# A decoder trunk step on one core: conditioning weights by input rows among the input tiles, the last expert's rows added by selection products, expert pieces held behind the gathers

## The chip, the cores and the metric

The kernel runs on one core of a Trainium2 chip. The metric is the device time of one execution in microseconds; the time before is the median of three runs. Engines are named as in the profile: PE (TensorE), DVE (VectorE), ACT (ScalarE), POOL (GpSimd) and SP (SyncE, which here only issues DMAs).

## The reference, cut to what matters

There are 512 prompt tokens and 8 sample tokens of width 1024, one layer. In words and shortened code:

```python
mod = silu(c) @ ada_w + ada_b                 # (9, 6144): sh1, sc1, g1, sh2, sc2, g2
h = rms_norm(x, norm1_g) * (1 + sc1) + sh1
z = h @ w_in                                  # 1792 columns = 14 tiles of 128
o = concat(pool(z), conformer_conv(z), rglru(z))
x = x + g1 * (o @ w_out)
h = rms_norm(x, norm2_g) * (1 + sc2) + sh2
x = x + g2 * moe(h)                           # top 4 of 32 experts, clamped SwiGLU
y = rms_norm(x, final_g)
```

Each expert has three 1024x1024 float32 matrices (gate, up, down), so the experts alone are 402 MB of weights. Each token's four expert rows are multiplied by its softmax weights and summed, with the down bias.

## The kernel before, in words

Semaphores and the order on each engine's instruction stream are written out by hand; each engine runs its own list in order, and a wait at the head of a list holds everything behind it.

**First part (0 to 208 us).** Weights arrive as pieces of 1 MB in eight slots of `raw`, loaded by SP in the order of the list `USE`; a load into a slot waits until PE has counted the former piece there in `chunk_used`. The first 2048 columns of `ada_w` come as eight pieces `ada`, each 128 input rows by 2048 columns. The other 4096 columns come as sixteen pieces `mod`, each 512 input rows by 512 columns; two pieces make one block of 512 columns, which `ada_block` multiplies into a PSUM bank, ACT or DVE (`ada_rows`, `scale_rows`) copies out, and POOL sends to `mod_d` in DRAM with four small DMAs. `w_in` comes as seven pieces `in`, each two tiles of 128 columns; `w_out` as four pieces `out`. For `in` and `out` the float32 product is made of three faster ones, so each such piece is split by `hi` (ACT) and `lo` (mostly DVE; POOL for the last two of `out`) into a high and a low part. PE works through `z_tiles(0)` to `z_tiles(6)`, with `old_states` (turning the loaded states) after the first, the two depthwise convolutions `convolve` after the third, and `gates`, `channel_sums`, two of the eight `ada_block` calls and `pool_mix` between the later ones; the last six `ada_block` calls follow behind `gates(3)`. `old_states` waits for all of the loads of `load_late`: the states, the block-diagonal weights, and eight loads of `ng2` (norm2_g). DVE has the recurrence: `before_root`, `after_root` (with the scan) and `lru_out` for each of four channel groups, and the splits of the mixer's output into `oT` high and low.

**Output projection and routing (208 to 285 us).** `project_out(t)` for four token tiles, `project_samples`, the second norm, the router, then index tables on DVE. POOL gathers the first two blocks of rows of `h2_d` by index (`xrow`), and PE turns them.

**Experts (285 to 1277 us).** 384 pieces of 1 MB in 18 buffers, `fetch(n)`: the first 3 early, up to n = 14 when the output projection is done, up to 17 when the router is done, and then one for each buffer that PE gives back (`m_used`). POOL scatters each block's output rows to `y_d` by index.

**Tail (1277 to 1333 us).** The last block is copied out and scattered, SP waits for all of the scatters and fetches each token's four rows back (`yrow`), tile by tile. PE adds the biases (`bias_sums`: weights by expert times `bdn`) and BY_PE of the four rows by products with diagonal matrices; DVE adds the others (`combine`), ACT squares, DVE scales (`finish`), SP stores. The samples come first.

Of the kernel before, what the change touches and what calls it, by code (L numbers as in the profile page):

```python
# [14 lines left out]
P = 128  # L15
# [12 lines left out]
BY_PE = (0, 2, 2, 3, 3)  # L28
# [11 lines left out]
USE = ([("ada", i) for i in range(ADA_A)] + [("in", i) for i in range(4)] + [("mod", i) for i in range(4)]  # L40
       + [("in", i) for i in range(4, WIN)] + [("mod", i) for i in range(4, ADA_B)] + [("out", i) for i in range(WOUT)])
# [54 lines left out]
def turns_before(s):  # L96
# [5 lines left out]
PRM_LOADS, LATE_LOADS, BC_LOADS = 15, 19, 3  # L102
X2_SLOTS = (5, 6, 7, 1)

EARLY, MIDDLE = 3, 15
# [5 lines left out]
SLOT = ([0, 1, 2, 3, 4, 5, 6, 7] + [0, 1, 2, 3] + [2, 5, 6, 7] + [4, 0, 1]  # L111
        + [3, 5, 6, 7, 2, 4, 0, 1, 5, 6, 7, 1] + [3, 2, 4, 0])
LOADS = [("mod", i) for i in range(13)] + [("out", 0), ("mod", 13), ("mod", 14), ("out", 1), ("out", 2), ("mod", 15), ("out", 3)]
# [6 lines left out]
def trunk_program(nc, x_prompt, x_sample, state_pool, state_conv, state_lru_conv, state_lru_h, c_prompt, c_sample,  # L120
# [8 lines left out]
    def place(start, *items):  # L129
# [25 lines left out]
    A0 = XC  # L155

# [21 lines left out]
    (bd_pool, bd_a, bd_x, modst, ng2, sT_conv, sT_pool, sT_lru, sT_h, h_tail, rc16,  # L178
     head, win_s), B1 = place(
        B0, ("bd_pool", [P, 2, P], F32), ("bd_a", [P, 4, P], F32), ("bd_x", [P, 4, P], F32), ("modst", [P, 2, P], F32), ("ng2", [P, 2, P], F32),  # L180
        ("sT_conv", [P, 2, NB * CB], F32), ("sT_pool", [P, 2, NB * PB], F32), ("sT_lru", [P, 4, NB * LB], F32),
        ("sT_h", [P, 4, NB], F32), ("h_tail", [P, 4, NB + 1], F32), ("rc16", [P, 2, 16], F32),
# [45 lines left out]
    (x2e, g2b, fgb, bdn, g2s, WT, diag), T0 = place(  # L228
        6 * CH * 4, ("x2e", [P, TT, D], F32), ("g2b", [P, D], F32), ("fgb", [P, D], F32), ("bdn", [E, D], F32),
        ("g2s", [NB, D], F32), ("WT", [E, TT, P], F32), ("diag", [P, TT, max(BY_PE), P], F32))  # L230
    (acc, out_t, sq_e), T1 = place(0, ("acc", [P, 2, D], F32), ("out_t", [P, TT, D], F32), ("sq_e", [P, D], F32))
    (yrow_a,), G1 = place(A0, ("yrow_a", [P, 2, K, D], F32))
    (_, yrow_b), G2 = place(N0, ("xrow_pad", [P, 2, D], F32), ("yrow_b", [P, 3, K, D], F32))
    assert G2 <= M2
    TAIL = (TT - 1,) + tuple(range(TT - 1))
    yrow = (yrow_b[:, 0, :, :], yrow_a[:, 0, :, :], yrow_a[:, 1, :, :], yrow_b[:, 1, :, :], yrow_b[:, 2, :, :])
    assert T0 <= 12 * CH * 4 and T1 <= 6 * CH * 4 and G1 <= W0
# [8 lines left out]
    with ctx:  # L246
# [100 lines left out]

        def hi_slot(c):
            return w_hi[:, split_no(c) % R_HI, :]

        def mod_bank(n):

            return bk[2 + n] if n < 2 else bk[n % 2]
# [71 lines left out]
        def _(sp):  # L425
# [47 lines left out]
            for i, w in enumerate(WIN_ORDER):  # L473
                load(C_IN[i], win[:, :, 256 * w:256 * w + 256])
                if i == 3:
                    late_loads()
# [1636 lines left out]
```

## Time and profile before

| | us |
|---|---|
| median of three runs (1330.03 to 1334.34) | 1331.99 |
| the profiled execution | 1334.82 |
| its span, first to last instruction | 1333.0 |
| PE / DVE / ACT / POOL busy | 1251.9 / 284.1 / 193.0 / 118.8 |
| first input tile done to last input tile done | 52.7 to 161.5 |
| first product of the output projection | 198.4 |
| first turn of gathered rows | 284.8 |
| last product of the last expert | 1277.1 |

A row of a timeline or of the chain gives the start, the duration and the work. In the timelines, what stands in brackets is the idle time of the engine before it and what ended that. A product in float32 is recorded as two matmul instructions. PEclk is TensorE's granted clock as a share of 2.4 GHz: 1.00 is 2.4 GHz and 0.50 is 1.2 GHz.

### The profile page before, as it was taken

How to read it: one execution, taken by the hardware profiler on the slowest of the kernel's cores; microseconds unless marked ns; L12 is line 12 of the kernel's file. 1: busy time of each engine (PE TensorE's matmuls, PEld its weight loads, DVE VectorE, ACT ScalarE, POOL GpSimd, SP SyncE). 2: the span in 40 equal slices, each digit the busy share in tenths (PEclk: the TensorE clock that was granted, in tenths of full speed). 3: DMA queues.
4: the chain of work that ended last, by engine and by line, in shares of the span. 5: the costliest groups of instructions: out<-in, count | busy, mean ns of one | idle time of the engine just before them, and what ended most of it. 6: DMA issues, size and time to landing. Idle time of an engine off the chain costs nothing.

```text
span 1333.0 us, 18761 instructions
## 1 busy us (share of the span) xinstructions
PE 1251.9 (94%) x7974; PEld 551.4 (41%) x7974; DVE 284.1 (21%) x562; ACT 193.0 (14%) x331; POOL 118.8 (9%) x178
## 2 busy tenths in 40 slices
PE   5889979959999999999999999999999999999976
PEld 2758847723333333333333333333333333333322
DVE  2643874673010000010000000001010010001027
ACT  3515251210000000000000000000001001000021
POOL 2011042010100000000001000000000001000000
PEclk9989979959999999999999999999999999999978
DMA  9647278399999999999999999999999999999973
GB/s 362 188 130 254 95 280 272 152 398 386 359 422 421 420 421 422 409 408 410 417 410 420 421 415 420 421 420 394 415 422 419 422 421 421 421 422 421 421 293 151
DMA packets 92004, 486.42 MB, mean 365 GB/s; under 512 B 13649, under 2 KB 21852, under 8 KB 41206
## 3 DMA queue, kind: packets, MB, share of 16 engines
q1 hardware_dynamic: 82451, 462.04, 86.3%
q0 software_dynamic: 8608, 20.82, 4.2%
q10 hardware_dynamic: 859, 2.32, 0.4%
q8 instruction: 65, 1.06, 0.3%
q14 instruction: 21, 0.17, 0.0%
HBM read 470.26 MB, written 18.04 MB: 366 GB/s over the span
## 4 chain that ended last, share of the span: by engine, by line
PE 81%; DMA 8%; DVE 5%; SPq 3%; ACT 1%; issue 1%; POOL 1%; ACTq 0%; DVEq 0%; POOLq 0%
PE psum L1941 61%; DMA raw<-in_moe_w_down 4%; PE psum L1593 4%; PE psum L1588 2%; PE psum L1589 2%; PE psum L1590 2%; SPq L518 2%; PE psum L1931 2%; PE psum L1760 1%; DMA cvs<-in_conv_dw 1%; PE psum L1656 1%; PE psum L2062 1%; DMA raw<-in_ada_w 1%; PE psum L1935 1%; POOL w_lo L687 1%
## 5 line engine op out<-in xcount | busy, mean ns | idle before, releaser
L1941 PE MATMUL psum<-raw,aT 128*64 128x512 f32 (+1 forms) x1728 | 301.2, 533 | 5.1 <-DMA raw<-in_moe_w_down 5.0
L1941 PE MATMUL psum<-raw,xb 128*64 128x512 f32 (+1 forms) x1920 | 304.6, 514 | 0.0
L1941 PE MATMUL psum<-raw,xa 128*64 128x512 f32 x1280 | 283.5, 595 | 0.0
L1514 DVE TENSOR_SCALAR act_t<-psum 128x512 f32<-128x512 f32 (+1 forms) x46 | 28.4, 642 | 874.7 <-PE psum L1941 874.7
L1941 PEld LDWEIGHTS psum<-raw,xb 128*64 128x64 f32 (+1 forms) x1920 | 100.6, 126 | 189.1 <-issue 176.7
L1941 PEld LDWEIGHTS psum<-raw,aT 128*64 128x64 f32 (+1 forms) x1728 | 98.3, 129 | 188.9 <-issue 166.7
L1941 PEld LDWEIGHTS psum<-raw,xa 128*64 128x64 f32 x1280 | 88.2, 137 | 169.7 <-issue 169.4
L701 POOL DMA_INDIRECT xrow<-h_scratch,gidx x24 | 27.4, 1143 | 464.1 <-PE psum L1593 430.0
L999 ACT ACTIVATE glu<-psum 128x512 f32<-128x512 f32 (+1 forms) x46 | 24.3, 559 | 291.8 <-PE psum L1941 291.8
L1588 PE MATMUL psum<-hT_hi,w_hi 128*128 128x260 f32 x208 | 59.4, 285 | 0.0
L1589 PE MATMUL psum<-hT_lo,w_hi 128*128 128x260 f32 x208 | 58.9, 283 | 0.0
L1590 PE MATMUL psum<-hT_hi,w_lo 128*128 128x260 f32 x208 | 58.7, 282 | 0.0
L713 POOL DMA_INDIRECT y_scratch<-yst_a,sunit x23 | 22.8, 993 | 305.9 <-ACT yst_a L1014 260.4
L1014 ACT ACTIVATE yst_a<-psum 128x512 f32<-128x512 f32 (+1 forms) x27 | 14.5, 558 | 210.3 <-PE psum L1941 210.3
L1588 PEld LDWEIGHTS psum<-hT_hi,w_hi 128*128 128x128 f32 x208 | 39.1, 188 | 1.1 <-issue 1.1
L1590 PEld LDWEIGHTS psum<-hT_hi,w_lo 128*128 128x128 f32 x208 | 39.2, 189 | 0.0
L1589 PEld LDWEIGHTS psum<-hT_lo,w_hi 128*128 128x128 f32 x208 | 39.1, 188 | 0.1
L1593 PE MATMUL psum<-ident,xrow 128*128 128x128 f32 (+2 forms) x192 | 27.9, 289 | 8.6 <-DMA xrow<-h_scratch,gidx 8.6
L1931 PE MATMUL psum<-btab,sel 128*128 128x512 f32 x76 | 34.3, 477 | 1.1 <-ACT xb L1024 1.1
L1593 PEld LDWEIGHTS psum<-ident,xrow 128*128 128x128 f32 (+2 forms) x192 | 23.5, 197 | 27.4 <-issue 18.7
L1593 PEld LDWEIGHTS psum<-ident,act_t 128*128 128x128 f32 x168 | 22.5, 208 | 27.0 <-issue 25.1
L1593 PE MATMUL psum<-ident,act_t 128*128 128x128 f32 x168 | 28.6, 302 | 1.8 <-DVE xb L1527 1.8
(403 smaller groups left out, 912.6 us busy)
## 6 DMA issues: line engine op xcount, KB each, us to landing
raw<-in_moe_w_gate SPq DMA_DIRECT2D x128, 1024.0 KB, 26.2
raw<-in_moe_w_up SPq DMA_DIRECT2D x128, 1024.0 KB, 26.4
raw<-in_moe_w_down SPq DMA_DIRECT2D x128, 1024.0 KB, 27.1
raw<-in_ada_w SPq DMA_DIRECT2D x24, 1024.0 KB, 7.6
raw<-in_w_in SPq DMA_DIRECT2D x7, 1024.0 KB, 12.4
x<-in_x_prompt SPq DMA_DIRECT2D x2, 2048.0 KB
raw<-in_w_out SPq DMA_DIRECT2D x4, 1024.0 KB, 12.8
yrow_a<-y_scratch SPq DMA_DIRECT2D x2, 2048.0 KB, 10.6
```

Of the source, the lines that this page charges most:

```text
L518: sp.dma_start(buf(slot).rearrange("p (k n) -> p k n", k=2), src).then_inc(m_full[slot], 16)
L701: g.indirect_dma_start(out=out, out_offset=None, in_=h2_d, in_offset=bass.IndirectOffsetOnAxis(ap=index, axis=0), bounds_check=h2_last, oo ...
L713: g.indirect_dma_start(out=out, out_offset=bass.IndirectOffsetOnAxis(ap=index, axis=0), in_=src, in_offset=None, bounds_check=last, oob_is ...
L999: ac.activation(glu[:, b, 0:bank.shape[1]], bank, ACT.Gelu_apprx_sigmoid).then_inc(glu_done, 1)
L1014: ac.activation(yst(n % Y_BUFS)[:, 0:8 * w], down_bank(s, b), ACT.Copy).then_inc(y_a, 1)
L1514: v.tensor_scalar(act_t[:, b, 0:bank.shape[1]], bank, 8.0, -6.0, ALU.min, ALU.max).then_inc(u_done, 1)
L1588: mm(out, lhi, rhi, start=start, stop=False)
L1589: mm(out, lhi, rlo, start=False, stop=False)
L1590: return mm(out, llo, rhi, start=False, stop=stop)
L1593: return nc.tensor.transpose(out, src, ident[0:rows, 0:rows])
L1931: mm(out, sel[:, :], btab[:, mat, :], start=True, stop=False)
L1941: last = mm(out[w * g4:w * g4 + w, :], x, weights[:, 8 * w * g4:8 * w * g4 + 8 * w], start=start, stop=stop)
```

## The change

It has three parts.

1. The sixteen `mod` pieces are cut like the `ada` ones: 128 input rows by 2048 columns, so that four blocks of columns grow together in one bank over eight pieces. `mods(first, count)` is put among the input tiles on PE, the two evictions of a half are `mod_rows` and `scale_rows`, and POOL sends 8 DMAs in place of 32. To free a bank, tiles of z alternate over three banks and not four. `ng2` is 2 loads in place of 8, and these stand behind the loads of `mod` 0 and 1. The products with g_lru (`lru_mul`) and the splits of the mixer's output are parted: DVE makes all of the high parts (`o_high`) and three low ones at the end, POOL five low ones, two `lo` of `out` before them and one behind.
2. `fetch` holds pieces 11 to 17 until the first two gathers have landed.
3. The last expert's rows are not scattered: their places in `y_d` are zeroed early, and in the tail a product with `pick` (a one-hot of the token times its weight) adds them, in the same product as the biases. The fetches no longer wait for the last scatter. BY_PE is 1, 2, 2, 3 for the four prompt tiles; the samples are worked on 128 partitions, all four rows by PE.

```diff
+            for i in range(4):
+                load_piece("in", i)
+            sp.wait_ge(chunk_used, STACK_SLOTS[0] + 1)
...
+            load_piece("mod", 0)
+            sp.wait_ge(zeroed, 2)
...
+            load_piece("mod", 1)
+            for q in range(2):
+                load_late(ng2[32 * q:32 * q + 32, :], norm2_g[:, 512 * q:512 * q + 512].to_broadcast([32, 512]))
+            assert late[0] == LATE_LOADS
+            load_piece("mod", 2)
...
+                if HELD <= n < NBUF:
+                    sp.wait_ge(x_rows[0], 16)
+                    sp.wait_ge(x_rows[1], 16)
...
+            for h in range(2):                      # POOL
+                g.wait_ge(ada_ev, 5 + h)
+                if h:
+                    g.wait_ge(ada_sc, 1)
...
+            lo(C_OUT[0])
+            lo(C_OUT[1])
+            for i, (kk, src) in enumerate(POOL_SPLITS):
+                g.wait_ge(o_hi, i + 1)
+                g.tensor_tensor(oT[:, :, 1, kk, :], by_tile(src)[0], oT[:, :, 0, kk, :].bitcast(F32), ALU.subtract)\
+                    .then_inc(o_split, 1)
+            lo(C_OUT[3])
...
             before_root(3)                          # DVE
-            split_conv()
             after_root(2)
-            lru_out(2)
-            scale_rows(4)
-            scale_rows(5)
             after_root(3)
-            lru_out(3)
-            split_pool()
-            for c in C_OUT[0:2]:
-                lo(c)
+            lru_mul(2)
+            lru_mul(3)
+            scale_rows()
+            lo(C_OUT[2])
...
+            for kk, src in POOL_SPLITS[0:4]:
+                o_high(kk, src, src[:, SEQ:TOK])
+            for m in range(4):
+                o_high(4 + m, x_lru[:, m, :], lru_s[:, m, :])
+            o_low(6, 5, x_lru[:, 1, :])
+            o_low(7, 6, x_lru[:, 2, :])
+            o_low(8, 7, x_lru[:, 3, :])
...
             z_tiles(1)                              # PE
             z_tiles(2)
+            mods(0, 3)
             convolve(0)
             convolve(1)
+            gates(0)
+            mods(3, 1)
+            gates(1)
             z_tiles(3)
-            gates(0)
-            ada_block(4, C_MOD[0])
-            gates(1)
-            ada_block(5, C_MOD[2])
-            z_tiles(4)
...
+            mods(4, 4)
+            z_tiles(4)
...
+            mods(8, 3)
             z_tiles(5)
+            pool_mix(0)
+            pool_mix(1)
+            mods(11, 2)
             z_tiles(6)
             gates(2)
+            mods(13, 1)
             gates(3)
-            for n in range(2, 8):
-                ada_block(4 + n, C_MOD[2 * n])
+            mods(14, 2)
...
-            pe.wait_ge(o_split, 4)
-            pe.wait_ge(oT_done, 4)
+            pe.wait_ge(o_split, 5)
+            pe.wait_ge(oT_done, 3)
...
+            for t in range(TT - 1):                 # PE, tail
+                for h in range(2):
+                    mm(bk[2 * t + h], pick[deep[h], h, t, :], last_y[deep[h], h, :], start=True, stop=False)
+                pe.wait_ge(fetched[t], 16)
```

## Rows read from the trace of the kernel before

**Rows 1.** Windows of the expert stage: busy us (instructions), granted clock, DMA share, GB/s
```profile
320.00:325.00 5.00, 5.00 (x48) 1.85 (x46) 0.00 (x0) 0.00 (x0) 0.00 (x0) 1.00 0.75 261
360.00:460.00 100.00, 100.00 (x513) 35.26 (x511) 7.17 (x14) 8.54 (x15) 7.13 (x7) 1.00 1.01 421
```

**Rows 2.** Waits of PE: total us, times, longest us
```profile
PE psum L1593 <- DMA xrow<-h_scratch,gidx: 8.6, 1, 8.6
...
PE psum L1656 <- DMA raw<-in_ada_w: 5.1, 1, 5.1
PE psum L1941 <- DMA raw<-in_moe_w_down: 5.0, 6, 2.2
```

**Rows 3.** Chain that ended last, 58 to 125 us: start, us, what
```profile
58.49 1.36 PE psum L1593 x14
...
81.33 5.59 DMA stack<-a_conv
87.01 16.37 PE psum L1760 x128
...
121.30 1.86 PE psum L1656 x64
```

**Rows 4.** Window of the convolution's start
```profile
90.00:92.00 2.00, 2.00 (x12) 0.45 (x8) 0.27 (x2) 0.00 (x0) 0.00 (x0) 0.51 0.00 0
```

**Rows 5.** Timeline of ACT behind the last input tile
```profile
161.49 0.60 ACT L899 ACTIVATE g_lru<-psum 128x520 f32<-128x520 f32 x1 [5.16 <-PE psum L1590]
164.14 0.69 ACT L875 ACTIVATE W<-psum,cols 128x520 f32<-128x520 f32 x1 [2.05 <-DVE oT L1205]
...
174.07 1.16 ACT L889 ACTIVATE W<-W 128x520 f32<-128x520 f32 x2
```

**Rows 6.** Timeline of DVE, the last channel group
```profile
184.60 0.69 DVE L1186 SCALAR_TENSOR_TENSOR W<-g_lru,W 128x520 f32<-128x520 f32 x1
...
187.91 0.17 DVE L1193 COPY h_tail<-W 128x9 f32<-128x9 f32 x1
...
188.92 0.43 DVE L1203 CAST oT<-W 128x512 fp32r<-128x512 f32 x1
...
189.59 0.69 DVE L1205 TENSOR_TENSOR oT<-W,oT 128x512 fp32r<-128x512 f32 x1
```

**Rows 7.** Timeline of POOL
```profile
196.80 2.05 POOL L683 DMA_DIRECT2D mod_scratch<-modst  x4 [3.56 <-ACT modst L886]
198.87 9.16 POOL L687 TENSOR_TENSOR w_lo<-raw,w_hi 128x2048 fp32r<-128x2048 f32 x2
...
267.49 1.80 POOL L694 MEMSET xrow<- 128x2048 f32 x1 [4.91 <-DMA x_scratch<-x]
```

**Rows 8.** Timeline of DVE beside POOL's memset
```profile
268.27 1.06 DVE L1337 CAST mask<-maskf 128x32 bf16<-128x32 f32 x1
```

**Rows 9.** Timeline of PE, the first tile of the output projection
```profile
198.38 0.48 PE L1588 MATMUL psum<-w_hi,oT 128*128 128x512 f32 x1
...
208.09 0.50 PE L1588 MATMUL psum<-w_hi,oT 128*128 128x512 f32 x1 [1.06 <-POOL w_lo L687]
```

**Rows 10.** Chain, the gather ahead of the experts
```profile
275.83 8.91 DMA xrow<-h_scratch,gidx
```

**Rows 11.** Timelines of the tail: PE, POOL, SP, and the landing times of yrow_a
```profile
1275.16 1.94 PE L1941 MATMUL psum<-raw,aT 128*64 128x512 f32 x8 [0.68 <-DMA raw<-in_moe_w_down]
...
1267.00 0.98 POOL L713 DMA_INDIRECT y_scratch<-yst_b,sunit  x1 [20.83 <-ACT yst_b L1014]
...
1284.44 0.95 SPq L581 DMA_DIRECT2D yrow_a<-y_scratch  x2
...
DMA to landing us min/median/max: 8.4/10.6/12.9
```

**Rows 12.** Timelines of the tail: PE's products and DVE
```profile
1314.88 5.42 PE L2082 MATMUL psum<-yrow_b,diag 128*128 128x512 f32 x12
...
1328.70 1.29 DVE L1572 SCALAR_TENSOR_TENSOR out_t<-acc,cols,fgb 128x1024 f32<-128x1024 f32 x1
```

More of the change, by code:

```diff
@@ new lines, in _ @@
+            n = extras(act, extra)
+            act.wait_ge(WT_ps, 1)
+            for q, h in ((slice(64, 64 + E), 0), (slice(32, 32 + E), 1)):
+                ac.activation(pick[q, h, 0:4, :].rearrange("p a b -> p (a b)"), bk[0][0:E, :], ACT.Copy)
+                ac.activation(pick[q, h, 4, :], bk[1][0:E, 0:P], ACT.Copy).then_inc(WT_done, 1)
+            for j in range(K):
+                ac.activation(diag_s[:, j, :], ident[0:NB, 0:32], ACT.Copy, scale=wts[0:NB, TT - 1, j:j + 1])\
+                    .then_inc(diag_done, 1)
@@ new lines, in _ @@
+            link(v.tensor_scalar(keys[:, :], iota1[:, 0:TT], float(-P), float(P + 1), ALU.mult, ALU.add))
+            link(v.tensor_scalar(keys[:, :], keys[:, :], hot_col[:, 1:2], None, ALU.add))
+            dve.wait_ge(WT_ps, 2)
+            for h in range(2):
+                q = slice(64 * h, 64 * h + 64)
+                for t in range(TT):
+                    weight = bk[4][q, P * t:P * t + P] if t < 4 else bk[5][q, 0:P]
+                    last = v.scalar_tensor_tensor(pick[q, h, t, :], iota1[q, :], keys[q, t:t + 1], weight,
+                                                  ALU.is_equal, ALU.mult)
@@ L1579, in _ @@
-            finish(TT - 1, TAIL[TT - 1])
+            combine_samples()
+            combine(0)
+            finish_samples()
+            for t in range(1, TT - 1):
+                combine(t)
+                finish(t - 1)
+            finish(TT - 2)
         @block.tensor
@@ L1958, in project, with down @@
                     last.then_inc(m_used, 1)
-            def down(outs, widths, slot0, full):
+            def down(outs, widths, slot0, full, at_=0, between=None):
                 for j in range(4):
                     slot = (slot0 + j) % NBUF
+                    if j == 1 and between:
+                        between()
                     pe.wait_ge(m_full[slot], full(j))
@@ new lines, in _, with last_weights @@
+            for t in range(TT):
+                out = bk[0][0:E, t * P:t * P + P] if t < 4 else bk[1][0:E, 0:P]
+                last = turn(out, wfull[:, t, :], P)
+            last.then_inc(WT_ps, 1)
+            def last_weights():
+                pe.wait_ge(WT_done, 2)
+                pe.wait_ge(picked, 1)
+                mm(bk[4], hot_e[64:96, :], pick[64:96, 0, 0:4, :].rearrange("p a b -> p (a b)"), start=True, stop=True)
+                mm(bk[5][:, 0:P], hot_e[64:96, :], pick[64:96, 0, 4, :], start=True, stop=True).then_inc(WT_ps, 1)
@@ new lines, in _ @@
+            pe.wait_ge(y_a, n * 2 + SENT)
+            pe.wait_ge(aT_a, n * 2 + ALL_BLOCKS)
+            c0 = first_chunk(E)
+            down([down_bank(E - 1, 0)], (64,), c0, full_at(c0), 2, last_weights)
+            pe.wait_ge(bdn_loaded, 32)
+            pe.wait_ge(picked, 2)
+            pe.wait_ge(diag_done, K + sum(BY_PE))
+            pe.wait_ge(y_a, n * 2 + (SENT + 2))
+            deep = (slice(0, 96), slice(0, P))
+            for g4 in range(4):
+                h, c = g4 // 2, 256 * (g4 % 2)
+                mm(bk[6][32 * g4:32 * g4 + 32, 0:256], pick[deep[h], h, TT - 1, 0:32], last_y[deep[h], h, c:c + 256],
+                   start=True, stop=False)
```

582 lines of the change are left out of this document (290 added, 292 removed).

## The prediction

> **What bounds the kernel now.** I read the windows first. From 360 us on the DMA engines are full (share 1.01, 421 GB/s) and PE is busy all of the time too [rows 1]; PE waits only 5.0 us in six pieces for weights of the experts [rows 2]. The reader should see that this stage of 990 us is held by both at once. DMA had slack only while PE was slow with the first two experts (261 GB/s at 320 to 325 us [rows 1]): there SP waited for buffers. So whenever PE begins its experts earlier or later, the whole stage and its end move with it, and the three parts of the change can be summed: the time at which the output projection is through, the time from there to the first expert, and the tail.
>
> Next I read the waits and the chain of the first part. PE waited 5.1 us for ada_w late in it [rows 2], and the chain goes through the stack copies and the convolution [rows 3], ACT and DVE behind the last input tile [rows 5, 6], POOL's DMAs and its two splits of w_out [rows 7], and into the fourth quarter of the first projection tile, which waited for POOL until 208.09 [rows 9]. The wait for the gather is 8.6 us [rows 2, 10].
>
> **The change, part one: the stage before the projection.** It is a chain, so I follow it in order.
>
> *A new wait behind the first input tiles.* old_states begins at 58.5 before [rows 3], at once when PE reaches it. After, two loads that it needs stand on SP behind the load of mod 1, whose slot is free only when the first input tiles are done: the same moment. PE, and everything behind it, then waits for a 1 MB piece and two small loads. The nearest row is the last stack copy, which landed 5.6 us after its issue [rows 3]; I take 5.7 (ends: 3 and 8). An idle PE loses its clock: after the wait before the convolution it ran at 0.51 at 90 to 92 us, five us after its restart at 87.01 [rows 4, 3], which costs 2.5 us. So the tiles behind come 8.2 us later. mods(0, 3) then fill the wait for the stacks, which keeps the clock up and saves the 2.5 us in the convolution (16.4 us before): it ends 5.7 us later.
>
> *Mod pieces ahead of the last tile.* Two pieces cost 1.86 us [rows 3], the same number of columns as after, so 0.93 each. Before, 4 stood ahead of the last tile; after, 13: 9 x 0.93 = 8.4, and 0.3 for a second set of bias products. gates(0) now stands directly behind the convolution and waits for its eviction, about 1 us. The last tile, evicted from 161.5 on [rows 5], is done at 161.5 + 5.7 + 8.4 + 0.3 + 1.0 = 176.9. DMA is no longer late, since all of these pieces are asked for 15 us or more ahead; the 5.1 us for ada_w go.
>
> *Behind the last tile.* gates(2) 1.8; from ACT's first tanh of it (164.14) to the first root's end (174.65) 10.5, less 1.2 for two tanh that are now earlier [rows 5]: 9.35. Two after_root of 3.5 (184.60 to 188.08 [rows 6]), two lru_mul of 0.9, scale_rows 0.7. Together 20.7: ada_sc at 197.6. The three remaining mod pieces hide under this; without that cover they would cost 2.8.
>
> *POOL.* Behind ada_sc it sends four DMAs, 2.05, then does two splits of w_out, 9.2 [rows 7], and five splits of 512 columns, a quarter of such a split each: 1.2 x 5 = 6. PE starts the projection only then; its PE sequencer also waits for DVE's eight high parts (a cast of 0.43 and a copy of 0.17) and three low ones of 0.7 [rows 6], 7.2 in all, which would lie beside POOL. With that cover the start is 197.6 + 2.1 + 15.2 = 214.9.
>
> *Whether that cover holds.* A cast of 32 columns took 1.06 us [rows 8] where one of 512 takes 0.43 [rows 6]; it began at 268.27 and ended at 269.33, where POOL's memset (267.49 plus 1.80 [rows 7]) ended. DVE's cast had waited for POOL's instruction. So casts and splits of the two engines take turns, and the start is 199.7 + 15.2 + 7.2 = 222.1. Ends: 214.9, and 227 if DVE's last parts get their turn only behind POOL's sixth long instruction. I take 222, because that row is the only one with the two side by side.
> By the Trainium skill, "SBUF — State Buffer", section "Who interferes with whom", VectorE's casts and copies, and its instructions with two SBUF inputs, wait for a whole GpSimd instruction that reads SBUF, and the other way round. That agrees with the row; by the page the start is 222, and if it did not hold here 214.9.
>
> *The projection.* A quarter of a tile is 12 products of 0.235, so 2.8; the first tile ended at 208.1 + 2.8 = 210.9 before [rows 9]. After: 222.1 + 11.2, and 2.5 for the clock, since PE has nothing to do ahead of it: 235.8. POOL's last split (4.6) is done ahead of the fourth quarter. What follows is PE work as before. Shift: **+24.9** (ends +14 and +30).
>
> **Part two: held pieces.** Before, all pieces up to 17 were in the queue ahead of the gathers, issued at 275.83, landed 8.9 us later [rows 10]. After, eight pieces ahead of them are over at about 280 (from 258 on, 2.5 us each at the rate of [rows 1]), and the gathers end perhaps 3 us earlier (below: 0, since the first 4 us are as crowded; above: 6). DMA then idles some 4.5 us until the held pieces start; it regains that at 320 to 360 us, where it had slack [rows 1]. **-3** (ends -6, and +1 if the idle time isn't regained).
>
> **Part three: the tail.** The last product ends at 1277.1 [rows 11]. Before, eviction, POOL's scatter and its landing had to pass until the fetches were issued at 1284.44. The scatter before it began at 1267.00 [rows 11]; the same chain behind it lets SP issue the first 2 MB at about 1274.5. They land 8.4 us later and the next ones each 4.5 to 5 behind [rows 11]: 1283, 1288, 1293, 1298. PE's bias products of 14 us go; those with pick (two per tile) are done ahead of each landing, and the clock does not fall, since no gap is over 2 us. A product costs 5.42 / 6 = 0.9 [rows 12]. The first tile needs two: DVE starts at 1284.7. DVE is then the chain, with operations of 1.3 [rows 12]: tile 0 five of them 6.4; sample finish 1.5; tiles 1 and 2 four each 5.1; tile 3 three 3.8; three finishes between them 1.4 each: 26.1, so 1310.8 with the last but one finish. ACT's square of the last tile hides partly behind that, then 1.6 more: 1312.4. Store and end 3.0, as from 1330.0 to 1333.0 [rows 12]: 1315.4. **-17.6** (ends -19; -12 if the clock falls and PE sets the pace). The selection's own work, evictions of 64 partitions by two engines and one-hots on DVE, lies under the last weights' landing; uncovered it would cost 5.
>
> **Sum.** 24.9 - 3 - 17.6 = +4.3 on the profiled execution's 1334.8, so 1339.1. The median of the runs shown lies 2.8 below that execution, so I expect 1336 for the median. About 0.3% (4 us) is what a measurement of this kernel can tell from no change.
>
> **The rivals.**
> - *No turns between DVE and POOL*, so faster. The projection starts at 214.9, and the sum is 4.3 - 7.2 = -2.9: 1329. For it: only one cast in the trace shows the wait, and beside a memset, not beside a subtraction. Each us by which the start lies under 213.8 makes it faster by more than 0.3%; the uncertainty of the chain before it (the new wait of 3 to 8, the 20.7) is as large. Chance 0.36.
> - *The tail at the low clock.* If PE's clock falls at 1278 as it did after the wait before the convolution, products cost 1.8, the last tile's eight end near 1318, and the tail saves 12 and less; with the held pieces' idle time not regained (+4) the sum is +14: 1346. Against it: the gaps are short. Chance 0.12.
> - *The fetches aren't earlier*: the scatter of the last but one block lands late in the crowd of the last weights. Then fetches leave at 1278, the tail saves 14, the sum is +8: 1340. Chance 0.12.
> - *The forecast*, the early loss a little over the late gain: 0.40, its own range 1331 to 1342.
>
> **How the numbers follow.** The range goes from 1319, where the first rival has its short new wait and the late gains are at their ends, to 1344. Faster: two thirds or more of the first rival and a little of the forecast, 0.33. Slower: half of the forecast and most of the second and third, 0.36. Same: 0.31.
>
> **What the profile would show.** Right: PE waiting 5 us for a DMA of ng2 at 58 us; the last input tile at 177; DVE casts of over 1 us beside POOL's subtractions at 200 to 220; the first projection product at 222; a gather of about 6 us; the first combine at 1285 relative to a last product at 1277, and an end 38 us behind that product. Wrong, if the projection starts ahead of 214, if PE waits for weights in the middle of the experts, or if the tail's DVE waits for PE.

## The result, and the profile after

The changed kernel took 1348.81 us (median of four runs, 1347.60 to 1350.91) against 1332.14 for the kernel before: ratio 1.0127, 95% interval 1.0105 to 1.0148, so 16.7 us slower. In a second set of runs of the same pair it was 1350.3 against 1331.92, ratio 1.0145 (1.0117 to 1.0174). The prediction was 1336 with a range of 1319 to 1344: the sign of its sum was right, the size was not, and the time lies outside the range. In the profile, which shows less of it, the executions are 1347.6 and 1334.8 and the spans 1345.5 and 1333.0, 12.5 apart.

The projection, at the end of the first stage, began nearly when it was forecast. The chain that ended last (start, duration, what), where [rows 3] have old_states at 58.49 (`ng2` is a part of the tile `adab`, and the trace gives it that name):
```profile
59.59 5.07 DMA adab<-in_norm_g
64.70 2.60 PE psum L1681 x14
```
The last input tile in ACT's timeline (start, duration, line, operation, idle before it), where [rows 5] have 161.49; the prediction said 176.9:
```profile
176.89 0.60 ACT L947 ACTIVATE g_lru<-psum 128x520 f32<-128x520 f32 x1 [5.13 <-PE psum L1678]
```
Then POOL, DVE and PE in front of the projection, the counterparts of [rows 7, 6, 9]:
```profile
199.68 8.96 POOL L724 TENSOR_TENSOR w_lo<-raw,w_hi 128x2048 fp32r<-128x2048 f32 x2
209.08 2.92 POOL L731 TENSOR_TENSOR oT<-W,oT 128x512 fp32r<-128x512 f32 x2 [0.44 <-DVE oT L1253]
...
216.39 4.74 POOL L724 TENSOR_TENSOR w_lo<-raw,w_hi 128x2048 fp32r<-128x2048 f32 x1
...
196.39 0.69 DVE L1329 SCALAR_TENSOR_TENSOR modst<-psum,adab 64x512 f32<-64x512 f32 x1
...
199.32 9.35 DVE L1252 COPY oS<-W 128x8 f32<-128x8 f32 x1
208.59 0.41 DVE L1253 CAST oT<-W 128x512 fp32r<-128x512 f32 x1
208.93 0.16 DVE L1252 COPY oS<-W 128x8 f32<-128x8 f32 x1
...
216.71 4.46 DVE L1252 COPY oS<-lru_s 128x8 f32<-128x8 f32 x1
...
221.41 1.88 DVE L1258 TENSOR_TENSOR oT<-x_lru,oT 128x512 fp32r<-128x512 f32 x3
...
223.40 0.77 PE L1676 MATMUL psum<-w_hi,oT 128*128 128x512 f32 x1 [23.49 <-DVE oT L1258]
```
A copy of eight columns takes 0.16 us when POOL stands still, 9.35 beside POOL's two long subtractions and 4.46 beside its last one. The projection begins 25.0 us later than before.

The convolution's matmul instructions (`--tile stack`: ns min/median/max, first and last start), first the kernel before, then the kernel after:
```profile
L1760 PE MATMUL psum<-stack,wdiag x128: 592/592/1062, 87.0 to 102.8; 128*32 128x512 f32 x128
```
```profile
L1843 PE MATMUL psum<-stack,wdiag x128: 592/592/593, 94.9 to 108.3; 128*32 128x512 f32 x128
```
None of them is slow any more, and the convolution ends 5.5 us later than before, as forecast (5.7).

From there I follow three landmarks: the first turn of gathered rows, the turn of act_t of the last expert (the moment at which the last but one block's products are through), and DVE's first combine of tile 0. The first turn, where before it was at 284.79 with a wait of 8.58:
```profile
308.68 1.55 PE L1681 MATMUL psum<-ident,xrow 96*128 96x96 f32 x8 [7.22 <-DMA xrow<-h_scratch,gidx]
```
The tail on PE, the counterpart of [rows 11]; before, the same turn of act_t was at 1266.01 and the last product ended at 1277.1:
```profile
1287.59 0.75 PE L1681 MATMUL psum<-ident,act_t 128*128 128x128 f32 x4
1292.52 1.25 PE L1681 MATMUL psum<-ident,wfull 128*32 128x128 f32 x5 [4.18 <-issue]
1293.70 2.73 PE L2025 MATMUL psum<-raw,aT 128*64 128x512 f32 x8
...
1297.63 5.37 PE L2025 MATMUL psum<-raw,aT 128*64 128x512 f32 x24
...
1307.55 3.78 PE L2168 MATMUL psum<-last_y,pick 96*128 96x512 f32 x4
```
And the chain of the tail in the kernel after:
```profile
1268.61 19.74 issue
1288.58 6.88 DMA y_scratch<-yst_b,sunit
1295.55 9.15 DMA yrow_s<-y_scratch
1304.74 2.87 PE psum L2160 x32
1307.62 3.71 PE psum L2168 x4
1311.33 2.33 PE psum L2172 x4
1313.75 1.29 DVE acc L1646
...
1341.11 1.28 DVE out_t L1658
```
The expert stage itself, from the first turn to the turn of act_t, is 981.2 us before and 978.9 after. From the turn of act_t to the end of the span the old tail took 67.0 us and the new one takes 57.9: a gain of 9.1, where the prediction had 17.6. The windows of the tail (busy us and instructions of PE, PEld, DVE, ACT, POOL; granted clock, DMA share, GB/s) show full DMA engines and, twice, a clock at its low level of 1.2 GHz, the second time just when tile 0 is due; between the two, from 1297 to 1302, it was back at 1.00:
```profile
1292.00:1297.00 5.00, 4.48 (x15) 1.65 (x16) 0.00 (x0) 3.14 (x11) 0.00 (x0) 0.67 0.96 370
1302.00:1307.00 5.00, 3.90 (x46) 1.44 (x42) 0.69 (x1) 0.59 (x1) 0.00 (x0) 0.86 1.00 374
1307.00:1312.00 5.00, 5.00 (x14) 1.82 (x7) 0.59 (x2) 0.00 (x0) 0.00 (x0) 0.50 1.02 403
```

### The profile page after: what moved, and what is told of

The parts are those of the page before. It is cut to its first block, busy times and chain, and to the rows that moved or that the text cites. A ratio compares the mean times of both kernels' runs of the same rounds, so it can differ in the third digit from the quotient of the medians.

```text
span 1345.5 us, 17913 instructions
## 1 busy us (share of the span) xinstructions
PE 1241.7 (92%) x7576; PEld 541.5 (40%) x7576; DVE 298.7 (22%) x582; ACT 194.1 (14%) x332; POOL 119.4 (9%) x161
## 4 chain that ended last, share of the span: by engine, by line
PE 83%; DVE 6%; DMA 6%; issue 2%; ACT 1%; SPq 1%; ACTq 0%; POOL 0%; DVEq 0%; POOLq 0%
PE psum L2025 62%; PE psum L1681 4%; PE psum L1676 3%; PE psum L1677 3%; PE psum L1678 3%; DMA raw<-in_moe_w_down 2%; PE psum L2015 2%; DVE oS L1252 1%; DMA cvs<-in_conv_dw 1%; PE psum L1843 1%; PE psum L1740 1%; PE psum L2019 1%; DMA yrow_s<-y_scratch 1%; PE psum L1753 1%; DMA xrow<-h_scratch,gidx 1%
## 5 line engine op out<-in xcount | busy, mean ns | idle before, releaser
L747 POOL DMA_INDIRECT xrow<-h_scratch,gidx x24 | 27.7, 1153 | 458.9 <-PE psum L1681 427.4
L1677 PE MATMUL psum<-hT_lo,w_hi 128*128 128x260 f32 x208 | 59.3, 285 | 0.0
L759 POOL DMA_INDIRECT y_scratch<-yst_a,sunit x22 | 21.9, 995 | 295.8 <-ACT yst_a L1060 260.4
L1676 PE MATMUL psum<-w_hi,oT 128*128 128x512 f32 x64 | 26.3, 411 | 23.5 <-DVE oT L1258 23.5
L1681 PEld LDWEIGHTS psum<-ident,xrow 128*128 128x128 f32 (+2 forms) x192 | 23.5, 198 | 26.0 <-issue 18.7
## 6 DMA issues: line engine op xcount, KB each, us to landing
raw<-in_moe_w_up SPq DMA_DIRECT2D x128, 1024.0 KB, 26.3
raw<-in_w_in SPq DMA_DIRECT2D x7, 1024.0 KB, 12.8
```

The costliest lines, as they stand in the source:

```text
L747: g.indirect_dma_start(out=out, out_offset=None, in_=h2_d, in_offset=bass.IndirectOffsetOnAxis(ap=index, axis=0), bounds_check=h2_last, oo ...
L759: g.indirect_dma_start(out=out, out_offset=bass.IndirectOffsetOnAxis(ap=index, axis=0), in_=src, in_offset=None, bounds_check=last, oob_is ...
L1676: mm(out, lhi, rhi, start=start, stop=False)
L1677: mm(out, lhi, rlo, start=False, stop=False)
L1681: return nc.tensor.transpose(out, src, ident[0:rows, 0:rows])
```

## The experiments

Times are medians; kernels that were run together share the runs of the kernel before (1332.07, 1331.10, 1331.67 and 1331.92 in the four groups). "D" is the time from the turn of act_t to the first combine of tile 0, "T" the time from the same turn to the end of the span. The kernel after has D 26.2 and T 57.9 in its first profile, 26.5 and 58.2 in its second.

### The two halves alone

The tail alone (part three on the kernel before):

> The kernel before with part three alone: the last expert's rows by selection products, nothing scattered behind the last but one block, the tail in the new order; the first stage and the queueing of the weight pieces are as before. From the end of the last but one block's down products (1266.0 before, 1287.6 after) to the end of the span are 67.0 us before and 57.9 after. Theory A (the tail is worth what the two traces show, 9.1, whatever the first stage does): 1323 against 1332. Theory B (the tail is worth the 17.6 of the prediction and part of it is lost only because of the new first stage): 1314.5. Theory C (the tail's gain is a gain against a late start only, since the DMA engines are full up to the last fetch in either kernel): within 4 us of 1332.

The first stage alone (the kernel after without parts two and three):

> The kernel after with parts two and three undone: the new first stage alone, with the old tail and no piece held back. The first projection product is 25.0 us later in the trace of after. Theory A (PE and DMA hold the expert stage together, so the shift goes through to the end): 1332 + 25 = 1357, the last product of the experts at about 1302 in the profile. Theory B (the shift is partly taken up by the expert stage, because DMA has more pieces in hand when PE begins): 1352 or less, and the time from the first turn of gathered rows to the last product shorter than the 992.3 of before by over 2 us.

Tail alone: 1326.33, ratio 0.9951 (0.9935 to 0.9967), 6.5 us gained; D 26.3, T 58.0. Theory A by the trace (T is what it was in the kernel after, so the first stage doesn't spoil the tail), though the timed gain is 3 us short of the trace's. B falls, and C would need a ratio above the interval. First stage alone: 1359.61, ratio 1.0208 (1.019 to 1.0227), 27.7 us lost; projection at 223.33, the last product ends at 1302.2, the expert stage is 980.4 long. Theory A: the shift goes through whole. The old tail has T 65.5 here, so the 67.0 of the first profile was on the long side, and the new tail is worth 7.5 to 9 us in the traces. The losses and gains of the parts add up: 27.7 - 6.5 and some 2 for the hold give 19, against 17 to 19 measured for the whole.

### The tail: loads behind the fetch, PE's loop

```
-            for u in range(TT - 1):
-                sp.dma_start(x2e[:, u, :], ...)
-            sp.dma_start(g2b[:, :], ...)
-            sp.dma_start(fgb[:, :], ...)
             ...
             sp.dma_start(yrow_s ...); sp.dma_start(yrow[0] ...)
+            g2b, x2e[0], fgb; then yrow[1], x2e[1], yrow[2], x2e[2], yrow[3], x2e[3]
```

> The kernel after, with the six loads of x2e, g2b and fgb (3 MB) behind the fetches of the samples and of tile 0 instead of ahead of them. In the trace of after the samples' rows land 9.2 us and tile 0's 14.8 us after their issue at 1295.5 and 1295.9, and DVE's first combine begins at 1313.75. Theory A (these 3 MB, some 7 us at 421 GB/s, stand ahead of the fetches in the DMA queues, and DVE's chain begins when tile 0 is there): tile 0 lands about 7 us after its issue, the first combine begins at 1306 to 1307, and the time is 6 to 7 us less: 1342. Theory B (the last weights fill the DMA engines and the loads that are moved have long passed): no change, 1349. Theory C (the moved loads now hold the later tiles back, so DVE stalls in the middle): the first combine earlier, but the end less than 3 us earlier.

1347.51, ratio 1.0118 (1.0096 to 1.0141). Tile 0's rows landed 9.0 us after their issue instead of 14.8 (A had about 7), but the first combine came only 3 us earlier (D 23.0, T 54.7), and the timed gain of 1.2 us is inside the uncertainty. With the landing early, PE's own chain was last. How much of the 3 us is the moved loads' is less clear than one trace suggests, since PE's standstill ahead of its last down products happened to be short here:
```profile
1294.73 0.72 PE L1688 MATMUL psum<-ident,wfull 128*32 128x128 f32 x5 [2.70 <-issue]
```
It was 4.18 in the kernel after. The five traces with the moved loads and the loop have D between 23.0 and 26.9, and it is small where the standstill is: 2.70, 3.71, 4.35, 4.88 and 4.96 us of standstill go with D 23.0, 24.0, 26.0, 25.7 and 26.9. With the loads where they were, six of seven traces have D between 25.9 and 26.7 (the seventh, of the run with ng2 first, 29.5). So the move alone is worth about 1 us on average.

```
-            n = extras(pe, extra)
+            n = 0
```

> The kernel after with the loop over the extra tasks left out of PE's program alone (the count of extra tasks is taken as 0 there; with these inputs PE does no product in it). PE stands still for 4.2 us ahead of its last down products in the trace of after (issue, 1288.3 to 1292.5), and the last product ends at 1303.0, 10 us ahead of the first combine. Theory A (the loop's registers and branches on PE cost this, and the last product is not what the end waits for, since the fetches wait for the last but one block): the gap goes, the last product ends 4 us earlier, the time changes by less than 1.5 us: 1348. Theory B (the last product sets the end): 1345, 4 us less. Theory C (the gap is a wait for something else): the gap stays.

1351.0, ratio 1.0144 (1.0121 to 1.0166): no gain. The gap did go (PE goes on at once, 0.19 us instead of 4.18), so C falls: it is the loop and the reading of its count. PE then waited 3.2 us for the samples' rows and 0.7 for tile 0's (D 27.7, T 59.3). So B falls too: the last product is not what the end waits for as long as the rows land late.

Both on the tail alone, in front of the old first stage:

> The kernel before with part three alone (as in the run of the tail alone), and the loads of x2e, g2b and fgb behind the fetches of the samples and of tile 0. In the tail alone tile 0's rows landed 15.5 us after their issue and the first combine began 26.3 us behind the end of the last but one block; with the loads moved in the whole change it was 23.0. Theory A (the landing and PE's own chain to tile 0 end nearly together, so one of them moved alone is worth 3 us): 1323, the first combine some 23 us behind that block. Theory B (with the earlier first stage nothing is queued in front of PE, so all 7 us show): 1319. Theory C (no gain, as the moved loads come late for the later tiles): 1326 or more.

> The kernel of the run beside it (tail alone, loads behind tile 0's fetch) with the loop over the extra tasks left out of PE's program alone (it does nothing with these inputs). Taken away alone this loop gave nothing, as the rows of y landed late; now they land early. Theory A (PE's standstill of 3 to 5 us ahead of its last down products is what is left in front of tile 0's products, once the landing is early): 3 to 4 us less than the run beside it, and the first combine about 19 us behind the last but one block. Theory B (PE waits for the last weights instead, which end at the same time): within 1.5 us of the run beside it.

With the loads moved: 1324.09, ratio 0.9946 (0.9927 to 0.9965), D 26.9, T 58.6. None of the three theories' figures for D came out: PE stood still for 4.96 us in its loop, 2.3 more than in the run with D 23.0, and its products for tile 0 ran at the low clock for longer. PE's timeline of this run:
```profile
1270.60 1.19 PE L1664 MATMUL psum<-ident,wfull 128*32 128x128 f32 x5 [4.96 <-issue]
...
1284.84 3.78 PE L2155 MATMUL psum<-last_y,pick 96*128 96x512 f32 x4
1288.41 3.26 PE L2159 MATMUL psum<-yrow_b,diag 128*128 128x512 f32 x4
...
1291.65 1.97 PE L2155 MATMUL psum<-last_y,pick 96*128 96x512 f32 x4
```
The same four products take 3.78 us at 1285 and 1.97 at 1292. The moved loads had also been using time in which the DMA engines now stand nearly idle (share 0.12 from 1268 to 1272, where the tail alone has 1.04 and 1.00); their bytes now come later. With the loop gone as well: 1323.56, ratio 0.9940 (0.9919 to 0.9961), D 21.4, T 55.7. The first combine is 5 us earlier, 2.4 short of A's 19, but the end only 3, and in the timed runs it can't be told from the run beside it. Here PE is never idle for more than 0.9 us between the end of the last but one block and the samples' products, and the clock falls for tile 0 all the same (windows, columns as above):
```profile
1277.00:1279.00 2.00, 1.17 (x20) 0.53 (x24) 0.56 (x1) 0.45 (x1) 0.00 (x0) 1.00 0.71 279
1279.00:1281.00 2.00, 2.00 (x30) 0.98 (x23) 0.00 (x0) 0.00 (x0) 0.00 (x0) 1.00 1.00 426
1281.00:1283.00 2.00, 2.00 (x4) 0.27 (x2) 0.00 (x0) 0.00 (x0) 0.00 (x0) 0.61 0.97 346
```
So the low clock at tile 0 is not the loop's. What stands ahead of it in every trace of the new tail are the samples' small products (32 of 8 rows); no run takes these away, so what makes the clock fall there stays open. The 2 us and more that were lost again stand in PE's timeline of tile 1, which also ran at the low clock behind its wait:
```profile
1293.74 5.40 PE L2159 MATMUL psum<-yrow_b,diag 128*128 128x512 f32 x8 [3.63 <-DMA yrow_b<-y_scratch]
```
That points to the bytes themselves. So, with 2 MB less to load:

> The kernel before with part three, the moved loads and without PE's loop over extra tasks (ran at 1323.6, ratio 0.9940), and 2 MB less to load in the tail: x2e of tile 0 stands for that of all tiles, and g2b stands in the place of fgb; so the residual rows of tiles 1 to 3 and the last norm's gain are left out. In the run with all bytes PE waited 3.6 us for tile 1's rows, and from the first combine to the end there passed 34.3 us against 31.75 in the kernel after. Theory A (once PE's standstill and the queue in front of tile 0 are gone, the DMA engines' bytes are the next limit): the wait for tile 1 goes, and the time is 3 us less, 1320.5, some 31.5 us from the first combine to the end. Theory B (DVE's chain or the clock is what is left): no change above 1 us.

1319.65, ratio 0.9917 (0.9891 to 0.9942), D 21.1, T 52.8, and 31.7 us from the first combine to the end. The span from the combine to the end is A's, which points to what the DMA engines have to carry as the third limit. Two things are against calling it shown: PE's wait for tile 1 shrank from 3.63 to 2.18 us and did not go, and the timed difference from the run with all bytes (0.9917 against 0.9940) is inside the uncertainty. This kernel leaves out work and is no candidate; it shows how close the three limits lie.

### The first stage: its links one by one

```
             load_late(st_conv ...)
+            load_late(ng2 ...)          # two loads
             load_piece("mod", 0)
             ...
             load_piece("mod", 1)
-            load_late(ng2 ...)
```

> The kernel after with the two loads of ng2 issued ahead of the loads of mod 0 and mod 1, together with the states. In the trace of after PE waits 6.0 us for them, the convolution ends 5.5 us later than before. Theory A (this wait is on the chain to the projection, as the prediction had it): PE's wait is gone, the first projection product begins 5 to 5.5 us earlier than at 223.4, and the time is 5 us less: 1344. Theory B (the copies of a_conv or the mod pieces are late next, and take up most of it): the projection begins at 221 or later, the time within 3 us of 1349.

1341.82, ratio 1.0083 (1.0066 to 1.01), against 1.0127 and 1.0145. The projection begins at 215.07: 8.3 us earlier, more than this theory A's 5.5, and what the prediction had priced for the wait with its clock (5.7 + 2.5). PE's windows from 65 to 70 us show where the rest comes from, first the kernel after, then this one:
```profile
65.00:70.00 5.00, 5.00 (x28) 4.69 (x27) 0.00 (x0) 1.06 (x4) 0.00 (x0) 0.50 0.01 3
```
```profile
65.00:70.00 5.00, 5.00 (x44) 5.00 (x43) 0.00 (x0) 0.60 (x1) 0.00 (x0) 1.00 0.00 0
```
28 products against 44: behind the standstill PE ran at its low clock, which cost the other 2.3 us. The convolution takes 14.0 us in both kernels and 16.4 before, so its gain doesn't hang on this wait: it is there with the wait and without it.

> The kernel after with DVE's eight high parts of o (eight copies of 8 columns and eight casts of 512) given to ACT, which stands still from 196.3 to 223.4 in the trace of after. DVE's first copy there takes 9.35 us beside POOL's two long subtractions, seven more 1.22 beside the short ones. Theory A (DVE's copies and casts and POOL's subtractions take turns, ACT's do not): the high parts are there by about 204, POOL does its five short subtractions back to back behind its two long ones, and the projection begins 4 to 6 us earlier, at 218 to 219; the time is 1344. Theory B (the 1.22 us are the price of the copies themselves, or ACT is held by POOL just as DVE is): ACT's copies take as long as DVE's did, the projection begins within 1.5 us of 223.4, the time stays at 1349.

1348.6, ratio 1.0139 (1.0118 to 1.016): within the uncertainty of the kernel after. The trace settles the mechanism all the same. ACT did its sixteen pieces at full speed beside POOL, so it is not held as DVE is:
```profile
197.44 0.61 ACT L1004 ACTIVATE oT<-W 128x512 fp32r<-128x512 f32 x1
197.96 0.19 ACT L1003 ACTIVATE oS<-W 128x8 f32<-128x8 f32 x1
...
201.77 0.61 ACT L1004 ACTIVATE oT<-x_lru 128x512 fp32r<-128x512 f32 x1
```
POOL no longer waited for DVE and did a short subtraction in 1.25 us instead of 1.5. But DVE's three low parts fell into the same trap, one of them for 19.5 us (the row holds all three):
```profile
201.18 20.68 DVE L1266 TENSOR_TENSOR oT<-x_lru,oT 128x512 fp32r<-128x512 f32 x3 [0.84 <-ACT oT L1004]
...
215.62 4.48 POOL L724 TENSOR_TENSOR w_lo<-raw,w_hi 128x2048 fp32r<-128x2048 f32 x1
```
The projection began at 221.96, with the chain ahead of it 0.9 later than in the kernel after: 2.4 us gained instead of 4 to 6, because POOL's last long subtraction still went first. The next edit takes that away:
```
+            g.wait_ge(oT_done, 3)
             lo(C_OUT[3])
```

> The kernel after with the loads of ng2 ahead of mod 0 and mod 1 (that alone: first projection product at 215.07, ratio to before 1.0083), and with POOL's last long subtraction (the low part of the last quarter of w_out) waiting for DVE's three low parts of o. In that run DVE's last copy takes 4.46 us beside this subtraction. Theory A (the two engines take turns, and DVE gets its turn only between POOL's instructions): DVE's last copy takes 0.2 us, the projection begins 4.3 us earlier, at 210.8, the last quarter of w_out is there at about 215.5, ahead of its first use at 219, and the time is 4 us less: 1337.5. Theory B (POOL's last subtraction becomes late for the fourth quarter of the first tile): the projection begins at 210.8 and PE waits for POOL in its first tile; the time is within 1.5 us of the run with ng2 alone, 1342.

1337.86, ratio 1.0048 (1.0032 to 1.0064). The last copy takes 0.16 us, the projection begins at 210.55 (A: 210.8), 4.5 earlier for one wait that was added (0.2 of them were there at the last input tile), and PE has no new wait in its first tile. Theory A.

> The kernel after with all edits that look cheap at once: ng2 ahead of the mod pieces (8.3 us in the trace), DVE's eight high parts on ACT (2.4), POOL's last subtraction behind DVE's low parts (4.4), and the six loads behind tile 0's fetch (1 to 3). Theory A (these are links of one chain and add up to the end): the projection begins at 208 to 209, the time is 1334, level with before. Theory B (what stays of the first stage's loss, 10 us, is not all that is left, as the experts take up less of an early start than of a late one): 1337 or more.

1331.76, ratio 1.0003 (0.9992 to 1.0013), projection at 208.23. The links add up, theory A, a little better than it said.

```
-            mods(8, 3); z_tiles(5); pool_mix(0); pool_mix(1); mods(11, 2); z_tiles(6)
-            gates(2); mods(13, 1); gates(3); mods(14, 2)
+            z_tiles(5); pool_mix(0); pool_mix(1); z_tiles(6)
+            gates(2); mods(8, 3); gates(3); mods(11, 5)
```

> The kernel with all four mends (first projection product at 208.2, time 1331.8, ratio 1.0003), and with mod pieces 8 to 12 behind the last input tile instead of ahead of it (eight pieces behind it instead of three). Theory A (each piece ahead of the last tile costs 0.93 us of PE, and those behind it lie beside the 20 us that ACT, DVE and PE's gates need): the last input tile 4.6 us earlier, the projection at 203.6, the time 1327. Theory B (ACT and DVE aren't through with the tiles in between, so the last tiles wait for them): the last input tile 2 us or less earlier, the time 1330 or more. Theory C (eight pieces no longer fit under the cover): the last tile 4.6 us earlier, but the projection by less, as DVE's scaling waits for the last piece.

1328.36, ratio 0.9981 (0.9964 to 0.9998). The last input tile is at 162.80 instead of 168.55, DVE's scaling at 183.48 instead of 188.04, the projection at 203.89: theory A, and the cover holds eight pieces. The last tile gained 5.75 us where A had 4.6. Of the 25.0 us, 19.5 are now accounted for by edits: 8.3, 4.5, 2.3 and 4.3. The 5.5 that stay would be the four pieces still ahead and the longer splits on POOL; that was not tried and is not shown.

This trace also bounds what was said of DVE and POOL. DVE's three low parts, which were held for 19.5 us before, got in here one by one between POOL's subtractions, though POOL's work was waiting for nothing (all of the high parts that it needed were there by 190.7):
```profile
190.78 1.70 DVE L1271 TENSOR_TENSOR oT<-x_lru,oT 128x512 fp32r<-128x512 f32 x1 [3.22 <-ACT oT L1009]
192.41 4.98 DVE L1271 TENSOR_TENSOR oT<-x_lru,oT 128x512 fp32r<-128x512 f32 x1
197.31 1.75 DVE L1271 TENSOR_TENSOR oT<-x_lru,oT 128x512 fp32r<-128x512 f32 x1
...
186.76 5.17 POOL L728 TENSOR_TENSOR w_lo<-raw,w_hi 128x2048 fp32r<-128x2048 f32 x1
191.90 4.94 POOL L728 TENSOR_TENSOR w_lo<-raw,w_hi 128x2048 fp32r<-128x2048 f32 x1
196.80 1.71 POOL L735 TENSOR_TENSOR oT<-W,oT 128x512 fp32r<-128x512 f32 x1
```
Each DVE instruction ends 0.55 us after a POOL instruction ends, and POOL's own are longer than beside ACT (4.48 and 1.25). Why DVE got its turn here and not in the runs before stays open; one difference is that POOL's first long subtraction began here while DVE was still on its own long one (185.27 to 187.56).

### The hold

> The kernel after with part two undone: the pieces from the eleventh on are no longer held behind the gathers. The gathers landed 7.6 us after their issue with the hold and 8.9 before it, PE's wait for them was 7.2 against 8.6, and 9.0 in the run with the new first stage alone. Theory A (the hold is worth the shorter gathers, and the DMA engines regain their idle time): 1 to 3 us slower than the kernel after, 1351. Theory B (the idle time of the DMA engines at 300 to 312 us isn't regained, since they are the bound up to the last fetch): 1 to 3 us faster, 1346. Theory C: no difference above 1 us.

> The kernel before with part three, the moved loads of the tail, and part two (the held pieces): all of the change but its first stage. Without the hold it ran at 1324.1, ratio 0.9946. Theory A (hold worth 2 us): 1322, ratio 0.993. Theory B (hold worth nothing or a loss in front of the earlier experts, since there the pieces were queued earlier): 1324 to 1326.

Without the hold: 1352.09, ratio 1.0157 (1.0138 to 1.0176), PE's wait for the gathers 8.8 us. With it added to the old first stage and the tail: 1322.49, ratio 0.9929 (0.9913 to 0.9945), against 0.9946, and the wait is 7.42 against 8.34. In both the medians lie as A has it, by 1.6 to 3.3 us, an effect no larger than its uncertainty, so no effect (C) isn't excluded; the gain without the hold that B has does not show. The first turn of gathered rows does not settle it either: 309.36 without the hold, 308.68 and 310.16 in the two traces with it. The second of these runs is the fastest kernel that does all of the work: all of the change but its first stage, with the six loads of the tail moved. It is 0.7% faster than the kernel before.

### The pair once more

> The kernel after, unchanged, beside the kernel before once more. In the first comparison the profiled executions were 12.8 us apart and the medians 16.7. Theory A (the profiled execution of before lay 2.8 us above its median and that of after 1.2 below its own by chance of the single execution, so the medians are the better measure): medians 16 to 17 us apart, and the profile of this run ends later than the first, its span 1347 to 1350. Theory B (the profile is right): medians 13 apart.

Medians 18.4 us apart, somewhat more than A's 16 to 17; the profile's span is 1346.9, just under what A said, and its execution 1349.07 is again 1.2 below its median. So the medians differ by 17 to 18, and the profiled pair by 12.8 to 14: the single execution of before lay 2.8 above its median, as the prediction had taken into account, and that of after did not lie above its own.

## Why the prediction was wrong, by its own steps

**The new wait behind the first tiles: right.** PE waited 6.0 us (predicted 5.7) and lost 2.3 to the clock (2.5). Taking the wait away moved the projection by 8.3 (8.2 by the prediction's terms). The convolution gained its 2.4 (2.5) and ended 5.5 us later than before (5.7).

**Mod pieces ahead of the last tile: right.** Last tile at 176.89 (176.9), 9.9 us of shift behind the convolution (9.7); five of the pieces moved behind it gave 5.75 us there and 4.3 at the projection.

**Behind the last tile, POOL, and the turns: right in mechanism, and in part by luck in size.** The scaling ended at 197.08 (197.6), the projection began at 223.40 (222.1). Two errors nearly cancel in that: from the end of POOL's two long subtractions the prediction had 13.2 us for five short ones and DVE's parts; they took 10.0, since a copy with a cast of DVE made a short subtraction only 0.25 us longer (1.50 against 1.25). And POOL's last long subtraction, which the prediction let stand ahead of DVE's last parts only at its upper end of 227, did stand there and cost 4.7. The sign "casts of over 1 us" came out for the copies of 8 columns (1.22); the casts took 0.41.
**The shift: 24.9 predicted, 25.0 at the projection.** It goes through the expert stage whole, as said. In the timed runs of the first stage alone it was 27.7.

**The hold: not shown.** -3 predicted; the medians point to a gain of 1.6 to 3.3, inside the uncertainty.

**The tail is the step that failed.** -17.6 predicted; -9.1 in the traces, -6.5 in the timed runs of the tail alone. From the turn of act_t to the first combine the prediction had 1284.7 - 1266.0 = 18.7 us, and it was 26.2; behind it 30.7 against 31.75. The fetches themselves left when they were forecast, 8.4 us behind the turn (8.5). Two paths then ended within 0.6 us of each other: tile 0's rows landed at 1310.7, and PE was through with the samples and with tile 0's products with `pick` at 1311.3. Three things were mis-sized in those 7.5 us:
- *The landing.* I took 8.4 us from [rows 11] for the first 2 MB. Those fetches of before were issued when the DMA engines stood nearly idle (share 0.07 from 1280 to 1285). The new ones are issued into full queues (share 0.99 from 1290 to 1295), behind 3 MB of loads that I had not counted: 14.8 us, 6.4 more. With these loads moved the engines were nearly idle again just ahead of the issue (share 0.08 from 1296 to 1298), and it was 9.0.
- *PE's standstill.* The loop over the extra tasks now stands ahead of the last down products: 4.18 us, which before lay inside the idle 6.77 us behind them. I had not counted what every moved step issues, branches included.
- *PE's products for the samples and the clock.* I wrote that the products with `pick` are done ahead of each landing, that no gap is over 2 us and that the clock doesn't fall. The gap of 4.18 slowed PE's last down products (granted 0.67 at 1292 to 1297). But the clock was back at 1.00 behind them and fell again at tile 0 (0.50 at 1307 to 1312), behind the samples' products of 2.87 us, for which I had no term: tile 0's four products with `pick` took 3.78 us in the place of 1.9 and the next four 2.53. It fell there in the three runs without the loop as well, in two of them with no idle stretch over 0.9 us ahead of it, so keeping gaps short was not enough.

These are not terms of a sum: the landing alone gave 1 to 3 us in D, the loop alone nothing, both of them 5, and then the bytes seem to be the limit. The sign "the tail's DVE waits for PE" that the prediction had named for being wrong came out: the first combine was released by PE's products. The rival "the tail at the low clock" had one of the three, with 12 us of saving and 1346; "the fetches aren't earlier" fell, since the scatter was issued 1.0 us behind its block in either kernel, landed 6.9 later in the kernel after, and the fetches left then.

**From the sum to the median.** The sum on the profile would have been +4.3; the profile shows +12.8, and these 8.5 are the tail's (49.4 us from the turn of act_t to the end predicted, 57.9 measured). Ahead of the tail two small errors cancel: the first turn of gathered rows moved by 23.9 us where the sum has 21.9, and the expert stage was 2.3 shorter. The other 4 us of the miss are between profile and median. Why the timed gain of the tail is 2 to 3 us smaller than the trace's, and the loss of the first stage as much larger, was not settled; one profile for each kernel is a draw from a spread of some 3 us.

## What to carry to other kernels

Take a transfer's time from a row in which the DMA engines were as full as they will be at its new time, and write down what is in the queue ahead of it. When PE, DMA bytes and an engine's program all end within a few microseconds of each other, price the removal of one of them at the distance to the second, not at its own length. Where POOL and DVE both work on SBUF, don't count on DVE getting in between POOL's instructions: put a wait on POOL where DVE has something short and urgent; one wait gave back 4.5 us. And before a gain of a few us is put down to an edit, see how much the same stretch varies between traces of kernels that don't differ in it.

## What the runs showed of the hardware

- A DVE instruction with two SBUF inputs was held for 19.5 us, across eight POOL subtractions that followed each other. In another run three such instructions (1.70, 4.98 and 1.75 us) each got in between two POOL subtractions.
- POOL's short subtraction took 1.25 us with ACT as the partner, 1.50 with DVE's copies and casts, and 1.71 with DVE's own subtractions.
- A loop over a count in a register with nothing to do in it cost PE 2.7 to 5.0 us in twelve traces, and 0.19 was left in the three without it. The granted clock was low behind it (0.67 in the kernel after). In one trace, of the run with ng2 first, it stayed at 0.50 from 1284 to 1296, and D was 3 us longer.
- In the new tail the granted clock fell to 0.50 around tile 0's products, behind 32 small products of 8 rows, with the loop and without it.
- The expert stage of 980 us varies by some 2 us either way from run to run (978.5 to 982.7 in the traces), more than several of the effects looked for here.
